# SSD segment sums from differences of running sums, and an earlier SSD state, in a two-layer hybrid trunk

## What was changed

The running sums are made on TensorE in four groups of 32 rows (each group: four heads of one tile, the sum once in the first four rows and once more in the next four), and ScalarE turns them into two operands of rows: one with minus the sum and ones, one with ones and the sum. VectorE multiplies the second by a pattern of heads. Four products of 32 rows by 128 columns then give all differences; ScalarE applies Relu with scale -1 and then Exp with scale -1, in two passes where it had one. The state product moves into the middle of the z projection and its copy between the second and third of VectorE's weights. The output products of the first head blocks are ordered ahead of the next `heads_cm`. `keep_busy` becomes longer in two places. Constants `row_kind` and `row_head` are made on GpSimd at the start.

```diff
         srw_bank = (7, 2, 7)
         sgla_bank = (1, 2, 1)
-        seg_bank = (7, 2, 7, 2)
+        seg_bank = (0, 1, 7, 2)
...
-        def seg_in(q):
-
-            return sc[q][:].rearrange("p b s -> p (b s)")
+        da_again = sc[0][:, 0, 0:P]
+        seg_left = sc[1][:, 0, 0:P]
+        cum_rows = sc[1][:, 1, 0:P]
+        seg_right = sc[0][:].rearrange("p b s -> p (b s)").rearrange("p (h s) -> p h s", h=4)
...
@@ -1382,6 +1394,9 @@
                         ssd_rows(1)
                 inc(T.transpose(bank[6][:, 0:P], xbc[:, 4, tile_(0)], ident[:]), "t_ssd_tm")
                 pe.wait_ge(*done("v_da", l))
+                pe.wait_ge(*done("v_lhs", l, 1))
+                for q in range(4):
+                    T.matmul(bank[6][32 * q:32 * q + 32, 3 * P:4 * P], da_again[:, 32 * q:32 * q + 32], tri_incl[:], start=True, stop=True)
                 T.matmul(bank[6][:, 2 * P:2 * P + SH], tri_after[:], da[:, 0, :], start=True, stop=True)
                 inc(T.matmul(bank[6][:, 2 * P + SH:2 * P + 2 * SH], tri_incl[:], da[:, 1, :], start=True, stop=True), "t_edge")
...
                 def seg(q):
-                    pe.wait_ge(*done("v_lhs", l, q + 1))
-                    if q >= 2:
-                        pe.wait_ge(*done("s_seg", l, q - 1))
-                    inc(T.matmul(bank[seg_bank[q]][:], tri_after[:], seg_in(q), start=True, stop=True), "t_seg")
+
+                    rows = slice(32 * q, 32 * q + 32)
+                    inc(T.matmul(bank[seg_bank[q]][:], seg_left[rows], seg_right[rows], start=True, stop=True), "t_seg")
...
-                rows_chain.add(m)
-                seg(0)
-                rows_chain.join(pe)
+                rows_done(m)
                 from_state(bank[4], gla_q, st_gla, "t_ygla")
-                seg(1)
-                seg(2)
-                proj(13, lambda: seg(3))
+                pe.wait_ge(*done("v_lhs", l))
+                pe.wait_ge(*done("s_edge", l))
+                pe.wait_ge(*done("s_xs", l))
+                for q in range(4):
+                    seg(q)
+
+                def ssd_state():
+                    pe.wait_ge(*done("v_xw", l))
+                    for g in range(2):
+                        ps = slice(HALF * g, HALF * g + HALF)
+                        m = T.matmul(bank[6][ps, 0:4 * HD], b_tm[:, ps], xw[:, 4 * HD * g:4 * HD * g + 4 * HD],
+                                     start=True, stop=True)
+                    inc(m, "t_sssd")
+
+                proj(13, ssd_state)
...
-                pe.wait_ge(*done("v_xw", l))
-                pe.wait_ge(*done("s_xs", l, 3))
-                pe.wait_ge(*done("s_edge", l))
-                pe.wait_ge(*done("s_seg", l))
-                for g in range(2):
-                    ps = slice(HALF * g, HALF * g + HALF)
-                    m = T.matmul(bank[2][ps, 0:4 * HD], b_tm[:, ps], xw[:, 4 * HD * g:4 * HD * g + 4 * HD],
-                                 start=True, stop=True)
-                inc(m, "t_sssd")
-
...
@@ -1467,6 +1481,7 @@
                 pe.wait_ge(*done("v_heads", l, 1))
                 heads_cm(0)
                 pe.wait_ge(*done("v_sssd", l))
+                pe.wait_ge(*done("s_seg", l))
                 for g in range(2):
                     ps = slice(HALF * g, HALF * g + HALF)
                     m = T.matmul(bank[2][:, 4 * HD * g:4 * HD * g + 4 * HD], xbc[ps, 5, tile_(1)], st_ssd[ps, :],
@@ -1474,16 +1489,17 @@
                     if g == 0:
                         rows_done(m)
                 inc(m, "t_yssd")
-                pe.wait_ge(*done("v_heads", l, 2))
-                heads_cm(3)
                 pe.wait_ge(*done("s_cat", l, 2))
                 mix(0, 0, (0, 1))
                 mix(0, 1, (0, 1))
+                pe.wait_ge(*done("v_heads", l, 2))
+                heads_cm(3)
+                pe.wait_ge(*done("s_z", l))
+                mix(1, 0, (0, 1))
                 pe.wait_ge(*done("s_cat", l, 4))
                 mix(0, 0, (6, 7))
                 mix(0, 1, (6, 7))
-                pe.wait_ge(*done("s_z", l))
-                mix(1, 0, (0, 1, 6, 7))
+                mix(1, 0, (6, 7))
...
-                keep_busy(1, 4)
+                keep_busy(1, 6)
...
-                keep_busy(1, 2)
+                keep_busy(1, 3)
...
-                def seg_operands():
-
-                    for q in range(4):
-                        if q == 0:
-                            dve.wait_ge(*done("v_gqk", l))
-                            dve.wait_ge(*done("v_da", l))
-                        j, h = q // 2, 4 * (q % 2)
-                        inc(V.tensor_tensor(seg_in(q).rearrange("p (h s) -> p h s", h=4), each(tri_incl[:], 4),
-                                            da[:, j, h:h + 4].unsqueeze(2).to_broadcast([P, 4, P]), ALU.mult), "v_lhs")
+                def da_by_rows():
+
+                    dve.wait_ge(*done("v_gqk", l))
+                    dve.wait_ge(*done("v_da", l))
+                    inc(V.tensor_copy(da_again.rearrange("p (q r h) -> p q r h", q=4, r=8),
+                                      da[:].rearrange("p j (g h) -> p (j g) h", h=4).unsqueeze(2).to_broadcast([P, 4, 8, 4])), "v_lhs")
 
                 gla_cum()
-                fill = [ssd_dt, gla_qk, seg_operands]
+                fill = [ssd_dt, gla_qk, da_by_rows]
                 for lev in range(5):
                     for j in range(TT):
                         n = lev * TT + j
@@ -1920,6 +1933,10 @@
                                         bank[srw_bank[i]][:, i * P:i * P + P].rearrange("p (b n) -> p b n", b=2),
                                         wide(anchor[:, :, 2, i], HD), ALU.mult), "v_srw")
 
+                dve.wait_ge(*done("s_edge", l))
+                inc(V.tensor_tensor(seg_right, cum_rows.unsqueeze(1).to_broadcast([P, 4, P]),
+                                    row_head[:].unsqueeze(2).to_broadcast([P, 4, P]), ALU.mult), "v_lhs")
+
                 dve.wait_ge(*done("t_yrw", l))
                 y = bank[5][:].rearrange("p (h n) -> p h n", n=HD)
                 mean = gn[:, 0].rearrange("p j h -> p (j h)")
@@ -1961,6 +1978,10 @@
                     inc(V.tensor_tensor(xdt(j).rearrange("p (h n) -> p h n", n=HD),
                                         heads[:, j, GW:GW + SW].rearrange("p (h n) -> p h n", n=HD),
                                         wide(dt[:, j, :], HD), ALU.mult), "v_xdt")
+                dve.wait_ge(*done("s_edge", l))
+                dve.wait_ge(*done("v_xdt", l, 1))
+                inc(V.tensor_tensor(xw.rearrange("p (h n) -> p h n", n=HD), xdt(0).rearrange("p (h n) -> p h n", n=HD),
+                                    wide(dte[:, 2, :], HD), ALU.mult), "v_xw")
                 yg, yg2 = (big[:, (4 + 2 * i) * S:(6 + 2 * i) * S] for i in range(2))
                 yg_h = yg.rearrange("p (h n) -> p h n", n=HD)
                 dve.wait_ge(*done("t_ygla", l))
@@ -1972,10 +1993,9 @@
                     dve.wait_ge(*done("s_seg", l, q + 1))
                     cb = k_cm[:].rearrange("p a b -> p (a b)")[:, q * P:q * P + P]
                     inc(V.tensor_tensor(seg_w4(q), seg_w4(q), each(cb, 4), ALU.mult), "v_w")
-                dve.wait_ge(*done("s_edge", l))
-                dve.wait_ge(*done("v_xdt", l, 1))
-                inc(V.tensor_tensor(xw.rearrange("p (h n) -> p h n", n=HD), xdt(0).rearrange("p (h n) -> p h n", n=HD),
-                                    wide(dte[:, 2, :], HD), ALU.mult), "v_xw")
+                    if q == 1:
+                        dve.wait_ge(*done("t_sssd", l))
+                        inc(V.tensor_copy(st_ssd[:], bank[6][:, 0:4 * HD]), "v_sssd")
                 dve.wait_ge(*done("s_rgla", l))
                 do(V.tensor_tensor(yg_h, yg_h, wide(rr, HD), ALU.mult))
                 for j in range(TT):
@@ -1985,8 +2005,6 @@
                 c.join(dve)
                 inc(ins, "v_heads")
                 group_norm_end()
-                dve.wait_ge(*done("t_sssd", l))
-                inc(V.tensor_copy(st_ssd[:], bank[2][:, 0:4 * HD]), "v_sssd")
                 for j in range(TT):
                     oh = heads[:, j, GW:GW + SW].rearrange("p (h n) -> p h n", n=HD)
                     c.add(V.tensor_tensor(oh, oh, wide(ssd_small[:, 2, l, :], HD), ALU.mult))
@@ -2239,13 +2257,21 @@
                 act.wait_ge(*done("t_edge", l))
                 inc(A.activation(b_tm[:], bank[6][:, 0:P], ACT.Copy), "s_xs")
                 inc(A.activation(dte[:, 2:4].rearrange("p a b -> p (a b)"), bank[6][:, 2 * P:2 * P + 2 * SH], ACT.Exp), "s_edge")
-                for q in range(4):
-                    act.wait_ge(*done("t_seg", l, q + 1))
-                    inc(A.activation(seg_w4(q), bank[seg_bank[q]][:].rearrange("p (h s) -> p h s", h=4), ACT.Exp), "s_seg")
-                    if q == 0:
+                act.wait_ge(*done("v_gqk", l))
+                cum_t = bank[6][:, 3 * P:4 * P]
+                A.activation(seg_left, cum_t, ACT.Identity, scale=row_kind[:, 0:1], bias=row_kind[:, 2:3])
```

(26 more changed lines are left out.)

## The computation

```python
cs = jnp.cumsum(da, axis=2)                       # running sum inside a chunk of 64
seg = jnp.exp(jnp.where(causal, cs[:, :, :, None] - cs[:, :, None, :], -jnp.inf))
cb = jnp.einsum('bctgm,bcsgm->bctsg', cm, bm)
y = jnp.einsum('bctsg,bctsge,bcsgep->bctgep', cb, seg, xdt)
cs_last = cs[:, :, -1]
d_state = jnp.einsum('bcsgm,bcsge,bcsgep->bcgepm', bm, jnp.exp(cs_last[:, :, None] - cs), xdt)
s_in = scan_chunk_states(d_state, jnp.exp(cs_last)[..., None, None])
y = y + jnp.einsum('bctgm,bctge,bcgepm->bctgep', cm, jnp.exp(cs), s_in)
...
heads_out = jnp.concatenate([o_gla, o_ssd, o_rwkv], axis=-1)
x = layer_norm(DEEPNORM_ALPHA * x + heads_out @ w_out[l], ln1_g[l], ln1_b[l])
```

## The kernel as it stood

| what | value |
|---|---|
| time, median of 3 runs | 856.96 us (856.76 to 857.52) |
| profiled execution, its own time | 853.69 us |
| its span in the trace | 852.0 us |
| TensorE matmul busy | 804.8 us, 94% |
| TensorE weight load busy | 438.1 us, 51% (overlaps matmul) |
| VectorE busy | 312.8 us, 37% |
| ScalarE busy | 188.7 us, 22% |
| DMA | 245.87 MB, mean 289 GB/s |
| mean granted TensorE clock | 0.976 of full speed |

### One profiled run, no edit

The page is one execution under the profiler, slowest core; times in us unless marked ns, Lnnn a source line. Parts: engine busy times, 40 slices in busy tenths (PEclk is TensorE's granted clock), DMA queues, the critical chain, the costliest instruction groups (busy, mean ns, idle before and its releaser), DMA issues. The chain is left out here.

```text
span 852.0 us, 13222 instructions
## 1 busy us (share of the span) xinstructions
PE 804.8 (94%) x5553; PEld 438.1 (51%) x5553; DVE 312.8 (37%) x638; ACT 188.7 (22%) x395; POOL 27.5 (3%) x106
## 2 busy tenths in 40 slices
PE   8999999988999999999699999999899999999994
PEld 8888566545433333333278886665453433333331
DVE  1296446553311212112343964464533211111214
ACT  1142323333111211000211423233421111100001
POOL 7200000000000000000020000000000000000000
PEclk9999999997999999999979999999899999999997
DMA  8955200396999999999965342003989999999992
GB/s 270 326 188 193 105 2 2 120 425 260 339 418 421 421 420 422 421 421 422 399 210 197 134 165 100 2 6 144 423 340 347 423 420 420 422 421 422 420 422 112
DMA packets 55172, 245.87 MB, mean 289 GB/s; under 512 B 8468, under 2 KB 13184, under 8 KB 30528
## 3 DMA queue, kind: packets, MB, share of 16 engines
q1 hardware_dynamic: 54096, 241.97, 71.4%
q0 software_dynamic: 1008, 2.95, 1.1%
HBM read 243.85 MB, written 1.05 MB: 287 GB/s over the span
## 5 line engine op out<-in xcount | busy, mean ns | idle before, releaser
L591 PE MATMUL bank<-ring,xg 128*64 128x512 f32 x528 | 130.5, 596 | 1.9 <-ACT xg L740 1.9
L1118 PE MATMUL bank<-x_cm,ring 128*128 128x256 f32 x576 | 128.2, 384 | 1.1 <-ACT x_cm L2096 0.9
L1118 PEld LDWEIGHTS bank<-x_cm,ring 128*128 128x128 f32 x576 | 110.5, 193 | 17.9 <-issue 1.6
L591 PE MATMUL bank<-ring_more,xg 128*64 128x512 f32 x432 | 109.1, 596 | 0.0
L834 DVE TENSOR_TENSOR y_lo<-bank,y_hi 128x512 fp32r<-128x512 f32 x32 | 22.1, 691 | 196.5 <-ACT y_hi L764 180.0
L591 PEld LDWEIGHTS bank<-ring,xg 128*64 128x64 f32 x528 | 38.9, 137 | 64.0 <-issue 60.2
L591 PEld LDWEIGHTS bank<-ring_more,xg 128*64 128x64 f32 x432 | 32.9, 137 | 60.3 <-issue 58.1
L623 PE MATMUL bank<-ring,x_cm 128*64 128x512 f32 x256 | 58.6, 597 | 1.1 <-DVE g_col L810 1.1
L1125 PE MATMUL bank<-ring,x_cm 128*128 128x512 f32 x128 | 57.7, 599 | 0.0
L1462 PE MATMUL bank<-ring,x_cm 128*128 128x512 f32 x128 | 55.6, 592 | 0.0
L623 PE MATMUL bank<-ring_more,x_cm 128*64 128x512 f32 x240 | 54.9, 595 | 0.0
(11 more groups left out here) (386 smaller groups left out, 888.0 us busy)
## 6 DMA issues: line engine op xcount, KB each, us to landing
ring<-in_exp_w_up SPq DMA_DIRECT2D x38, 1024.0 KB, 14.0
ring<-in_exp_w_gate SPq DMA_DIRECT2D x32, 1024.0 KB, 14.7
ring<-in_exp_w_down SPq DMA_DIRECT2D x32, 1024.0 KB, 15.0
ring_more<-in_exp_w_down SPq DMA_DIRECT2D x30, 1024.0 KB, 13.9
ring_more<-in_exp_w_gate SPq DMA_DIRECT2D x30, 1024.0 KB, 14.7
ring<-in_w_in SPq DMA_DIRECT2D x24, 1024.0 KB, 8.2
ring_more<-in_exp_w_up SPq DMA_DIRECT2D x24, 1024.0 KB, 15.0
ring<-in_w_out SPq DMA_DIRECT2D x8, 1024.0 KB, 6.3
```

Source lines behind the costliest of these rows:

```text
L591: m = T.matmul(b[half_of(n, i), :], x[:, 4 * h + k, :], w[:, k, :], start=(h == 0 and k == 0), stop=(h == 1 and k == 3))
L1118: m = T.matmul(out_, w[:, k, c:c + n], x_cm[:, k, :], start=(k == 0), stop=(k == KD - 1))
```

## A guess before measuring

TensorE was taken to bound the kernel where the change acts. Savings of 2.0, 1.2 and 0.4 us summed to 3.6 us a layer, 7.2 us for two, giving 849.8 us, range 844.5 to 854.0 us.

## On the chip

The edit saved 1.3% of the run time.

The changed kernel took 845.88 us in the median (842.47 to 847.54, four executions) against 856.86 us (854.14 to 857.52, four): ratio 0.9873, 95% interval 0.9831 to 0.9915. Timed again over eleven executions beside the kernel before it took 847.28 us against 855.32 us: ratio 0.9925, interval 0.989 to 0.9959. One kernel's time differs between executions by more than ten microseconds here, along with the granted clock: 35 executions of the kernel before ran from 846.61 us at a mean clock of 0.982 to 858.08 us at 0.974.

A forecast was written before the change was run, and what follows sets the result against it.

The forecast's parts named there:

- first two terms: In each layer's mixers: cheaper segment products, 2.0 us saved, and vanishing waits between state product and output products, 1.2 us.
- the third: VectorE's work within the triangular inversion, where TensorE waits: fewer wide operands may give 0.4 us a layer.
- the longer keep-busy: Longer useless TensorE work was said to fit in a wait; no gain was counted for it.
- the four segment products of 32 rows overlap: Products using 32 of the array's 128 rows should overlap: about 1.0 us in place of about 3.4 us of issue time.
- segment sums: On TensorE in the mixers: overlapping segment products, less 0.4 us for sums and drain, save 2.0 us a layer.
- earlier state: Between state product and output products: state inside the z projection and its early copy remove waits of about 1.2 us.
- The running sums and the uncovered drain: Sums ahead of the segment products, and the drain the first product used to cover: a guessed cost of 0.4 us.
- The inversion: The triangular inversion, where TensorE waits 1.5 us in total for VectorE: fewer wide operands may give 0.4 us.
- The clock: Behind the first router: a clock drop avoided or added moves the time by up to 4 us either way.

## Review

### Why the prediction held, and which of its terms were off

The prediction was 849.8 us, from a TensorE chain 3.6 us shorter in each layer. Measured were 845.88 us at first and 847.28 us over more executions. That the sum came so near is in part luck: its first two terms were too large, the third too small, the keep-busy gained what had not been counted, and the kernel before, timed over more executions, took 855.32 us and not the 856.96 us from which the sum was taken off.

**The main cause is the shorter TensorE chain in the mixers: 3.2 us in each of the two layers, 6.4 us in all.** In both traces of the changed kernel the stretch from the first turn of the SSD's x rows to the last turn of heads is 33.35 us in both layers; before it was 35.64 and 35.65 us. A further 0.9 us a layer comes ahead of it, in the triangular inversion, where TensorE's longest wait for VectorE, 0.86 us, is gone; the longest left there is 0.3 us. In the first layer the choice of experts comes 3.2 us earlier too, so nothing up to the router gives it back. By time, the changed kernel with keep-busy left short took 849.40 us against 854.42 us, 5.0 us less (ratio 0.993 to 0.9985) at a mean clock of 0.974 against 0.976; the longer keep-busy on the kernel before gained 3.5 us, and both together 8.0 us.

**That the four segment products of 32 rows overlap was right.** Their busy time fell from 4.1 to 1.1 us; 1.0 had been estimated.

**That segment sums and earlier state each bring their own share was wrong.** The prediction added 2.0 us for the first and 1.2 us for the second. With the new segment sums alone, and one useless product put in to see them at full clock, the stretch was 35.38 us: they shorten it by 0.3 us, or by at most 1.1 without that product (an estimate from its issue time, 2 x 0.43 us). Moving the state and the output products alone shortens it by 0.4 us; both together shorten it by 2.3 us. Segment products that end earlier bring TensorE earlier to the state's copy, and it then waits 1.14 us for VectorE in place of 0.45. In the changed kernel TensorE takes the state at 151.26 us, while VectorE comes to the copy's old place only at 152.61 us: with the copy moved ahead TensorE keeps the time. State, copy and the order of the output products were only moved together, so their shares are read from the traces and not from runs of their own. The other way round, moving the state alone puts its product into the z projection, where it costs about what it saves later, and the wait that it removes was short. The Trainium skill warns in "TensorEngine Tiling (Array Packing)", section "PSUM Bottleneck", that after a gain on TensorE the copying out of PSUM may become the limit. The case is close to it: the copy that TensorE waits for is from PSUM, but it is late by its place in VectorE's program, not by its own 0.42 us.

**The running sums and the uncovered drain were taken at 0.4 us.** TensorE loses 0.91 - 0.35 = 0.56 us of its lead between the turns of the x rows (131.04 to 130.13 us) and the products of C and B (133.60 to 133.25 us), where the sums stand; the drain is not in this figure. **The inversion was taken at 0.4 us a layer** and gave 0.9; the 1.5 us read as its whole wait is that of one group of its products, and with the other group it was 2.0 us.

**The clock was given as up to 4 us either way, with no sign, and the longer keep-busy as free. The runs show a part that costs and one that gains.**
- With the segment sums alone the mean granted clock was 0.964 to 0.972 in all ten executions, under the lowest of the kernel before, 0.974. By mean clock and span about 52 us then run at 1.2 GHz, against about 41 us before. What that costs is an estimate: half of the 10.5 us more, some 5 us, if TensorE bounds the kernel there. That is at least what this part of the change gains in two layers (0.3 to 1.1 us in the stretch and 0.9 us in the inversion, each twice), and that kernel was no faster (854.77 against 854.42 us). One profiled execution shows where: from 136.4 to 143.2 us, over products of 64 x 64, the segment products and the start of the z projection, with TensorE busy 3.88 us of the first 4. The whole changed kernel runs the same instructions there up to the segment products, at full clock in all its traces, so this work alone does not bring the fall.
- The longer keep-busy gains. On the kernel before it took the median from 854.42 to 850.89 us (ratio 0.9937 to 0.9996) and the mean clock from 0.976 to 0.980. On the changed kernel its removal took the median from 847.28 to 849.40 us and the clock from 0.977 to 0.974, a difference that its interval doesn't clear. That it fits in a wait was right: the choice of experts comes at 193.75 us with the short and with the long one. What the prediction gave at nothing is its effect on the clock.
- In sum the changed kernel's mean clock, 0.977, is that of before, 0.976. So the 8.0 us of the second timing is mostly the 6.4 us of the shorter chain, with the longer keep-busy making up for a lower clock: without it the mean clock is 0.9739 against 0.9757, some 3.0 us more at 1.2 GHz by mean clock and span, and half of that, 1.5 us (an estimate), is what the 5.0 us fall short of 6.4 by.
- The 11.0 us of the first timing, over four executions of each, is not what more executions gave. In the two profiled executions 4.5 us lie between the choice of experts and the first expert's products, where the half clock stood at 197.0 to 207.2 us before and at 185.9 to 192.8 us after. The changed kernel with the short keep-busy shows the same good position (842.31 us, the fastest of its twelve), while its median, 849.40 us, is well above; so the 4.5 us of the traces must not be taken for a gain of the median.

**What stays open:** why the clock falls over the segment products in the trace with the segment sums alone and not in those of the whole change, and where the executions without a trace lose theirs. Putting one full product back at the old place did not restore it (0.972, 857.06 us). Whether more of them, or others elsewhere, would was not tried.

### What to carry to other kernels

Shortening one engine's work is worth what the next wait leaves of it: before pricing it, look in the timeline for the tile it would then wait for, and where that tile's producer stands in its own engine's program. If products on the whole array are replaced by a few on parts of it, look at the granted clock afterwards and not only at the busy share. Where a kernel's time differs between executions by more than the change, compare landmarks within the traces (at full clock the same stretch agreed to 0.01 us in both layers), and time both kernels over many executions.

### What the runs showed of the hardware

Four float32 products of 32 x 128 by 512 columns keep TensorE busy for 1.1 us, four on the whole array for 4.1 us. The granted clock fell to half, to 1.2 GHz, in stretches in which TensorE's records show it busy 3.88 of 4 us, when its work was products of 64 x 64 and the first of 32 x 128 (136 to 140 us in the kernel with the segment sums alone); over the same instructions it stayed at 2.4 GHz in the traces of the whole change, so no run shows what brings the fall. Where the half clock falls differs between executions: 57 executions of the kernel before ran from 846.3 to 858.1 us, the shortest at a mean clock of 0.982 and the longest at 0.974. A stretch at half clock is cheap where TensorE waits anyway: with one of 6.8 us in the router the choice of experts kept the 3.2 us by which the last heads had come earlier (193.75 against 196.92 us), while the one of 10.2 us over the gathers and first products cost 4.5 us.
